# Selection stage of a hybrid decoder layer: scores two tiles ahead, extremes early, unit steps spread, copies at once

## The chip, the cores and the metric

The kernel runs on all eight cores of one Trainium2 chip, one program with other data on each, and the cores don't speak to each other. The metric is the device time in microseconds of the slowest core. TensorE is PE in the profile, VectorE DVE, ScalarE ACT, GpSimd POOL, and SyncE SP.

## The reference

One layer of a decoder, on two prompts of 4096 tokens and eight sample tokens. What matters here is the selection of keys and the attention over them (B batches, T queries; heads and projections are left out):

```python
s = jnp.einsum('bthd,bsd->bths', q_idx, k_idx, preferred_element_type=jnp.float32) * (IDX_DIM ** -0.5)
score = jnp.einsum('bths,bth->bts', jax.nn.relu(s), w_idx.astype(jnp.float32))      # 16 index heads
score = jnp.where(admissible[None], score, -jnp.inf)                                # causal
_, idx = lax.top_k(score, top_k)                                                    # 256 keys per query
s = jnp.einsum('btkgd,btskd->btkgs', q, k_sel, ...) * (HEAD_DIM ** -0.5)            # 8 heads, 2 kv heads
p = jax.nn.softmax(jnp.where(valid[:, :, None, None, :], s, -jnp.inf), axis=-1)
o = jnp.einsum('btkgs,btskd->btkgd', p, v_sel)
```

Beside it lie the projections (u, z_a and z_b among them), a gMLP branch on v, and an output projection with a residual and a norm.

## The kernel before

Cores 0 to 3 share the first prompt and cores 4 to 7 the second. Each core takes eight blocks of 128 queries of its prompt, chosen so that block i sees at most 4(i + 1) key blocks of 128. The program runs in stages: keys and values of all 32 key blocks (`kv_mm`, 0 to 220 us); index queries and queries of its own 1024 tokens (`proj`, to 464 us); the selection stage (to 1206 us); the v branch; the gates and branch projections; the output projection. Nothing orders the engines but the semaphores: each engine has its own list of instructions, written by hand in `pe_program`, `act_program`, `dve_program`, `pool_program` and `sp_program`, and does them strictly in the order written.

**The selection stage** works on query blocks i = 0 to 7. TensorE does, in this order: `idx_block(0)`, `idx_block(1)`, attention 0, `idx_block(2)`, attention 1, and so on to `idx_block(7)`, attention 6, the tail, attention 7.

- `idx_block(i)` (TensorE L887, ScalarE L1224) has 8(i + 1) pairs. A pair is `idx_scores` (L844, two matmuls of 512 columns into two banks of 0 to 3), a relu of both banks on ScalarE (L1190), and, every second pair, `idx_sum` (L860), which sums relus into bank 4. After eight pairs ScalarE copies 512 columns of scores out (`score_copy`, L1222). The scores of pair m + 2 are issued before the sum of pair m.
- Between the pairs TensorE does work that fills its gaps: 24 units of the u, z_b and z_a projections, 16 steps each (`fill_step`, L882 and L883). `units` (L424) says how many lie in each index block, `steps_at` (L433) at which pairs; the remaining seven are the tail, between attention 6 and 7. ScalarE empties a unit's two banks with `unit_out` (L1213), SP sends it to a spill tensor.
- VectorE makes the threshold of block i from its scores. `setup` (L1582) adds the causal penalty to the last 512 columns, takes maximum and minimum (L1590, L1594, L1596) and makes a bracket (L1569 to L1579). `iterate` (L1604 to L1609) counts the scores above the middle of the bracket, 16 times. `mask` (L1619) writes `negm`, which attention i waits for.
- Attention i has two groups of four heads, g = 0 and 1, and 4(i + 1) tiles in each. A tile is `att_scores` (L948 and L949, into bank 1 or 3 in turn), an exp on ScalarE (`exps`, L1205, into one of three PT buffers) and `att_pv` (L965, four matmuls of 129 columns into banks 5 and 6, or 7 and 4). TensorE issues the scores of one tile ahead of the PV of the tile before:

```python
att_scores(i, g, kb)          # waits for the exp of tile n - 2
if kb >= 1:
    att_pv(i, g, kb - 1)      # waits for its exp
```

- A group ends with `normalise` on VectorE (L1626, L1631), `att_out` on TensorE (L973, four transposes) and `out_copy` on VectorE (L1637). For g = 0, `att_out` stands behind the third tile of g = 1; for g = 1, it stands at pair 7 of the index block that follows, and `out_copy` behind two more iterations of the next block. Between the normalisations VectorE does iterations of block i + 1, so that it is not idle during attention i.

SP's queue begins with x of block 0, g_in, x of blocks 1 to 3 and some small loads (L441 to L456); POOL's begins with the eight pieces of wkvki (L509). `kv_mm(0)` waits for these pieces one after the other.

## Time and profile before

| what | value |
|---|---|
| time, median of 3 runs | 1788.0 us (1787.96 to 1792.42) |
| the profiled execution's own time | 1802.7 us |
| its slowest span (core 6) | 1801.7 us |
| spans of die 0 (cores 0 to 3), of die 1 (medians) | 1784.6 us, 1801.2 us |
| mean granted TensorE clock, die 0 and die 1 | 0.970, 0.956 |
| busy on the slowest core: PE, DVE, ACT, POOL | 89%, 49%, 41%, 9% |
| chain of waits that ended last: PE, DVE, ACT, issue | 76%, 8%, 7%, 5% |

A span goes from a core's first to its last instruction. The granted clock is 1 at 2.4 GHz and 0.5 at 1.2 GHz. Busy PE counts matmuls that overlap, with ends that are modelled, so starts are the surer reading: the distance from one start to the next of the same kind is what something costs. A row of a timeline ends, in brackets, with the time for which the engine was idle before it, and with what ended this.

### The profile page before, as it was taken

The numbers are of one execution on the slowest core, as the hardware profiler recorded it, in microseconds if no ns is written. First come the engines' busy times: TensorE is split into PE (matmuls) and PEld (weight loads), VectorE is DVE, ScalarE is ACT, GpSimd is POOL, SyncE is SP. The second block draws the span as 40 slices with busy tenths as digits, with TensorE's granted clock in tenths as the row PEclk, the third lists the DMA queues.
The fourth block names the chain that finished last, engine by engine and source line by source line (L and its number), as shares of the span: only waits on it lengthen the run. The fifth ranks groups of instructions, "written<-read, shape, count | busy, mean of one in ns | idle before, by whom it ended". The sixth has DMA issues, their size and how long they took to land.

```text
span 1801.7 us, 29633 instructions; the slowest of 8 cores (1782.6 to 1801.7 us)
## 1 busy us (share of the span) xinstructions
PE 1602.6 (89%) x10778; PEld 747.3 (41%) x10778; DVE 890.3 (49%) x1487; ACT 747.0 (41%) x1099; POOL 157.4 (9%) x311
## 2 busy tenths in 40 slices
PE   2999988999867888888988888899799999999998
PEld 1666544444323333333333333344344444444443
DVE  2777610036776675867668659318811111111233
ACT  2667512100656777887869861451010110000111
POOL 1223311000100000000000001000001111010000
PEclk9999999999979999999999998998788999999999
DMA  9687546432211102020100103923046764443342
GB/s 238 226 260 242 145 73 105 71 59 48 32 35 36 36 10 44 8 47 1 36 19 19 36 1 63 197 55 78 13 76 109 122 118 85 71 71 53 141 163 94
DMA packets 41675, 150.33 MB, mean 83 GB/s; under 512 B 5672, under 2 KB 6203, under 8 KB 35134
## 3 DMA queue, kind: packets, MB, share of 16 engines
q0 software_dynamic: 28032, 89.68, 26.8%
q1 hardware_dynamic: 13504, 58.76, 10.2%
q8 instruction: 92, 1.51, 0.3%
q14 instruction: 47, 0.39, 0.1%
HBM read 194.01 MB, written 25.18 MB: 122 GB/s over the span
## 4 chain that ended last, share of the span: by engine, by line
PE 76%; DVE 8%; ACT 7%; issue 5%; DMA 2%; POOL 1%; DVEq 0%; ACTq 0%; POOLq 0%
PE psall L804 22%; PE psall L882 10%; PE psall L1089 7%; PE psall L1080 7%; PE psall L678 6%; PE psall L844 6%; PE psall L965 5%; PE psall L949 3%; PE psall L948 3%; ACT arena L1205 2%; PE psall L860 2%; DVE arena L1604 2%; DMA arena<-wkvki 2%; ACT arena L1190 2%; PE psall L679 2%
## 5 line engine op out<-in xcount | busy, mean ns | idle before, releaser
L804 PE MATMUL psall<-arena 128*128 128x512 bf16 x1824 | 450.6, 383 | 1.7 <-DVE arena L1383 1.2
L1604 DVE TENSOR_SCALAR_CACHE_REDUCE arena<-arena 128x512 uint8<-128x512 f32 (+7 forms) x128 | 334.2, 2611 | 13.5 <-DVE arena L1609 0.3
L1190 ACT ACTIVATE arena<-psall 128x1024 bf16<-128x1024 f32 x288 | 282.3, 1026 | 50.5 <-PE psall L844 49.8
L882 PE MATMUL psall<-arena 128*128 128x512 bf16 x768 | 212.7, 387 | 25.4 <-DVE arena L1637 12.7
L1205 ACT ACTIVATE arena<-psall 128x512 bf16<-128x512 f32 x288 | 170.1, 597 | 88.5 <-PE psall L949 82.1
L844 PE MATMUL psall<-arena 128*128 128x512 bf16 x576 | 173.4, 386 | 23.2 <-ACT arena L1190 18.9
L1756 DVE TENSOR_TENSOR arena<-psall,arena 128x512 f32<-128x512 f32 x64 | 41.2, 686 | 294.5 <-PE psall L1081 294.5
L678 PE MATMUL psall<-arena 128*128 128x512 bf16 x512 | 147.2, 387 | 19.7 <-DMA arena<-wkvki 9.2
L965 PE MATMUL psall<-arena 128*128 128x129 bf16 x1152 | 114.6, 223 | 49.0 <-ACT arena L1205 38.6
L804 PEld LDWEIGHTS psall<-arena 128*128 128x128 bf16 x1824 | 116.9, 97 | 89.5 <-issue 18.4
L1273 ACT ACTIVATE arena<-psall 128x512 f32<-128x512 f32 x32 | 19.1, 597 | 317.5 <-PE psall L811 317.5
L811 PE MATMUL psall<-arena 128*128 128x1 bf16 x891 | 148.5, 167 | 0.0
L965 PEld LDWEIGHTS psall<-arena 128*128 128x128 bf16 x1152 | 73.1, 98 | 170.5 <-issue 166.6
L811 PEld LDWEIGHTS psall<-arena 128*128 128x128 bf16 x891 | 86.7, 97 | 110.2 <-issue 12.2
L1089 PE MATMUL psall<-arena 128*128 128x512 bf16 (+1 forms) x576 | 126.3, 382 | 3.5 <-DVE arena L1767 3.5
L1080 PE MATMUL psall<-arena 128*128 128x512 bf16 x512 | 125.7, 386 | 0.0
L948 PE MATMUL psall<-arena 128*128 128x512 bf16 x288 | 112.5, 391 | 10.5 <-DVE arena L1619 10.5
L679 PE MATMUL psall<-arena 128*128 128x128 bf16 x512 | 113.6, 222 | 0.0
L949 PE MATMUL psall<-arena 128*128 128x512 bf16 x288 | 112.7, 391 | 0.0
L882 PEld LDWEIGHTS psall<-arena 128*128 128x128 bf16 x768 | 54.2, 97 | 103.4 <-issue 62.8
L1089 PEld LDWEIGHTS psall<-arena 128*128 128x128 bf16 (+1 forms) x576 | 55.7, 97 | 73.8 <-issue 6.4
L678 PEld LDWEIGHTS psall<-arena 128*128 128x128 bf16 x512 | 50.7, 99 | 84.5 <-issue 29.9
(281 smaller groups left out, 1761.5 us busy)
## 6 DMA issues: line engine op xcount, KB each, us to landing
arena<-x_all SPq DMA_DIRECT2D x40, 1024.0 KB, 7.1
arena<-wfm POOLq DMA_DIRECT2D x80, 512.0 KB, 5.8
arena<-wout POOLq DMA_DIRECT2D x16, 512.0 KB, 5.8
y_own<-arena POOLq DMA_DIRECT2D x8, 1024.0 KB, 4.2
spill<-arena SPq DMA_DIRECT2D x24, 256.0 KB, 5.7
arena<-spill SPq DMA_DIRECT2D x3, 2048.0 KB, 14.1
knew<-arena POOLq DMA_DIRECT2D x32, 128.0 KB, 4.0
vnew<-arena POOLq DMA_DIRECT2D x32, 128.0 KB, 5.5
```

The costliest lines, as they stand in the source:

```text
L678: pe.matmul(ps[bKV][:, 0:512], lhsT=htb3[:, c, :], rhs=Wk3[:, c, 0:512], start=(c == 0), stop=(c == 15))
L804: pe.matmul(ps[pa + hf][:, 0:512], lhsT=w3[:, c, :], rhs=hT3[:, c, hf * 512:(hf + 1) * 512], start=(c == 0), stop=(c == 15))
L811: ins = pe.matmul(ps[6][:, scol:scol + 1], lhsT=w3[:, c, :], rhs=hsT[:, c:c + 1], start=(c == 0), stop=(c == 15))
L844: ins = pe.matmul(ps[pa + u][:, 0:512], lhsT=qiT[:, t8 * 128:(t8 + 1) * 128], rhs=kiT_all[:, cols], start=True, stop=True)
L882: pe.matmul(ps[banks[hf]][:, 0:512], lhsT=w3[:, c, :], rhs=hT3[:, c, hf * 512:(hf + 1) * 512], start=(c == 0), stop=(c == 15))
L949: pe.matmul(ps[bk][:, 0:512], lhsT=negm[:, kb * 128:(kb + 1) * 128], rhs=identB4, start=False, stop=True).then_inc(att_pe.sem, att_pe.up(( ...
L965: ins = pe.matmul(acc, lhsT=pt[:, u * 128:(u + 1) * 128], rhs=v4[:, kb, g, 0:129], start=(kb == 0 and u % 2 == 0), stop=(kb == nkb - 1), s ...
L1080: pe.matmul(ps[4 + hf][:, 0:512], lhsT=w3[:, c, :], rhs=src3[:, c, hf * 512:(hf + 1) * 512], start=(c == 0), stop=(c == 7))
L1089: ins = pe.matmul(ps[banks[gi]][0:nparts, 0:512], lhsT=lhs_fn(c), rhs=v3(wo[gi][c // 4], 4)[:, c % 4, :], start=(c == 0), stop=(c == 15))
L1190: act.activation(out=Rb[n % 4], in_=psall[:, pa * 512:(pa + 2) * 512], func=AF.Relu).then_inc(idx_act.sem, idx_act.up(n))
L1205: act.activation(out=PT[n % 3], in_=ps[1 + 2 * (n % 2)][:, 0:512], func=AF.Exp, scale=SCALE).then_inc(att_act.sem, att_act.up(n))
L1604: v = done(dve.tensor_scalar(out=jnk3[:, 0:span], in0=accs[i % 2][:, 0:span], scalar1=TC[:, k:k + 1], scalar2=None, op0=ALU.is_ge, op1=ALU ...
```

## The change

- `att_scores` uses three banks, `SB = (1, 3, 2)`, and waits for the exp of three tiles before; the loop issues the scores of tile k + 2 before the PV of tile k, across the two groups. `att_out(i, 0)` stands before the last tile's PV.
- `setup` takes maximum and minimum of all columns but the last 512 as soon as the copy of the last but one group of scores is there, and the maximum of the last 512 by itself.
- `units` has 2 in place of 1 for index block 1, so 6 units are left for the tail. `steps_at` spreads the steps of a block from its third pair (m = 2) on, with two empty places after each unit but the last.
- `att_out(i - 2, 1)` stands at pair 0 of `idx_block(i)`, and the wait for its copy at pair 2. On VectorE both `out_copy` follow the second `normalise`; before the normalisations stand 2 and 3 iterations in place of 1 and 3.
- SP loads x of blocks 1, 2 and 3 only when pieces 1, 4 and 7 of wkvki have landed.
- The sample row's denominators go to bank 0 in place of bank 2, which attention now uses.

```diff
@@ -275,6 +275,7 @@
     rmax = bs[:, 66:67]
     rmin = bs[:, 67:68]
     rmin2 = bs[:, 68:69]
+    rmax2 = bs[:, 71:72]
     lo0 = bs[:, 69:70]
     w0 = bs[:, 70:71]
     thr = bs[:, 72:80]
@@ -412,6 +413,8 @@
     def attn_tiles(i):
         return [(i, g, kb) for g in range(2) for kb in range(4 * (i + 1))]
 
+
+    SB = (1, 3, 2)
     obank = ((5, 6), (7, 4))
     atiles = [t for i in range(OWN) for t in attn_tiles(i)]
     anum = {t: n for n, t in enumerate(atiles)}
@@ -421,7 +424,7 @@
 
 
 
-    units = [0, 1, 2, 2, 3, 3, 3, 3]
+    units = [0, 2, 2, 2, 3, 3, 3, 3]
     tail_unit = sum(units)
 
     def unit_block(f):
@@ -432,10 +435,12 @@
 
     def steps_at(i, m):
 
-        first, n, npairs = 16 * sum(units[:i]), 16 * units[i], 8 * (i + 1)
-        if m < 8:
-            return range(0)
-        return range(first + n * (m - 8) // (npairs - 8), first + n * (m - 7) // (npairs - 8))
+
+        first, n, npairs = 16 * sum(units[:i]), max(0, 18 * units[i] - 2), 8 * (i + 1)
+        if m < 2:
+            return []
+        v = range(n * (m - 2) // (npairs - 2), n * (m - 1) // (npairs - 2))
+        return [first + 16 * (x // 18) + x % 18 for x in v if x % 18 < 16]
 
 
     def sp_program(sp):
@@ -448,6 +453,9 @@
         load_x(0)
         sp.dma_start(out=gbc, in_=g_in_d.partition_broadcast(128)).then_inc(in_const[1].sem, in_const[1].up("gbc"))
         for p in range(1, NX):
+
+            w = (1, 4, 7)[p - 1]
+            sp.wait_ge(in_wkvki[w].sem, in_wkvki[w].at(0))
             load_x(p)
         sp.dma_start(out=qrel, in_=qrel_d).then_inc(in_const[0].sem, in_const[0].up("qrel"))
         sp.dma_start(out=kposb, in_=kpos_d.partition_broadcast(128)).then_inc(in_const[3].sem, in_const[3].up("kpos"))
@@ -894,9 +902,9 @@
                     idx_scores(i, *pairs[m + 2])
                 if j % 2 == 1:
                     idx_sum(i, kg, j)
-                if m == 7 and i >= 2:
+                if m == 0 and i >= 2:
                     att_out(i - 2, 1)
-                if m == 8 and i >= 2:
+                if m == 2 and i >= 2:
 
                     pe.wait_ge(att_dve.sem, att_dve.at((i - 2, 1, "c")))
                 if i == 0:
@@ -936,15 +944,20 @@
                               start=(g == 0 and h == 0), stop=False, skip_group_check=True)
                 pe.matmul(acc, lhsT=Vxs[:, g * 128:(g + 1) * 128], rhs=Pbs[0:1, 16 + 4 * g:20 + 4 * g], start=False, stop=True, skip_group_check=True)
             for h in range(2):
-                pe.matmul(ps[2][:, 0:8], lhsT=ones_b, rhs=Pbs[:, 8 * h:8 * h + 8], start=(h == 0), stop=False)
-            pe.matmul(ps[2][:, 0:8], lhsT=ones_b[0:1, :], rhs=Pbs[0:1, 16:24], start=False, stop=True).then_inc(smp_pe.sem, smp_pe.up("PV"))
+                pe.matmul(ps[0][:, 8:16], lhsT=ones_b, rhs=Pbs[:, 8 * h:8 * h + 8], start=False, stop=False, skip_group_check=True)
+            pe.matmul(ps[0][:, 8:16], lhsT=ones_b[0:1, :], rhs=Pbs[0:1, 16:24], start=False, stop=True,
+                      skip_group_check=True).then_inc(smp_pe.sem, smp_pe.up("PV"))
 
         def att_scores(i, g, kb):
             n = anum[(i, g, kb)]
-            bk = 1 + 2 * (n % 2)
+            t = n - anum[(i, 0, 0)]
+            bk = SB[t % 3]
             tok = slice(i * 128, (i + 1) * 128)
-            if n >= 2:
-                pe.wait_ge(att_act.sem, att_act.at(n - 2))
+            if t >= 3:
+                pe.wait_ge(att_act.sem, att_act.at(n - 3))
+            if t == 2 and i == OWN - 1:
+
+                pe.wait_ge(fill_act.sem, fill_act.at((23, 1)))
             pe.matmul(ps[bk][:, 0:512], lhsT=kT3[:, g, kb * 128:(kb + 1) * 128], rhs=qT3[:, 4 * g:4 * g + 4, tok], start=True, stop=False)
             pe.matmul(ps[bk][:, 0:512], lhsT=negm[:, kb * 128:(kb + 1) * 128], rhs=identB4, start=False,
                       stop=True).then_inc(att_pe.sem, att_pe.up(("s", n)))
@@ -999,16 +1012,17 @@
                 sample_scores()
             if i == 2:
                 sample_pv()
-            for g in range(2):
-                if i == 0 and g == 1:
+            tiles = attn_tiles(i)
+            for t in tiles[:2]:
+                att_scores(*t)
+            for k, t in enumerate(tiles):
+                if k + 2 < len(tiles):
+                    att_scores(*tiles[k + 2])
+                att_pv(*t)
+                if i == 0 and k == 3:
                     sample_kT()
-                for kb in range(4 * (i + 1)):
-                    att_scores(i, g, kb)
-                    if kb >= 1:
-                        att_pv(i, g, kb - 1)
-                    if g == 1 and kb == 2:
-                        att_out(i, 0)
-                att_pv(i, g, 4 * (i + 1) - 1)
+                if k == len(tiles) - 2:
+                    att_out(i, 0)
 
 
         def vb_mm(i):
@@ -1202,7 +1216,7 @@
                 act.wait_ge(att_pe.sem, att_pe.at(("s", n)))
                 if n >= 3:
                     act.wait_ge(att_pe.sem, att_pe.at(("pv", n - 3)))
-                act.activation(out=PT[n % 3], in_=ps[1 + 2 * (n % 2)][:, 0:512], func=AF.Exp, scale=SCALE).then_inc(att_act.sem, att_act.up(n))
+                act.activation(out=PT[n % 3], in_=ps[SB[(n - anum[(i, 0, 0)]) % 3]][:, 0:512], func=AF.Exp, scale=SCALE).then_inc(att_act.sem, att_act.up(n))
 
         def unit_out(f):
 
@@ -1581,9 +1595,14 @@
 
         def setup(i):
             ac = accs[i % 2]
-            span = 512 * (i + 1)
             last = slice(i * 512, (i + 1) * 512)
             pn = pen[:, (i % 2) * 512:(i % 2 + 1) * 512]
+            if i > 0:
+
+                dve.wait_ge(score_act.sem, score_act.at(gnum[(i, i - 1)]))
+                dve.tensor_reduce(out=rmax2, in_=ac[:, 0:i * 512], axis=AX.X, op=ALU.max)
+                v = done(dve.tensor_reduce(out=rmin2, in_=ac[:, 0:i * 512], axis=AX.X, op=ALU.min))
+                dve.wait_ge(self_dve.sem, v)
             dve.wait_ge(score_act.sem, score_act.at(gnum[(i, i)]))
             v = done(dve.tensor_tensor(out=ac[:, last], in0=ac[:, last], in1=pn, op=ALU.add))
             dve.wait_ge(self_dve.sem, v)
@@ -1591,12 +1610,12 @@
             dve.wait_ge(self_dve.sem, v)
             v = done(dve.scalar_tensor_tensor(out=ac[:, last], in0=pn, scalar=-2.0, in1=ac[:, last], op0=ALU.mult, op1=ALU.add))
             dve.wait_ge(self_dve.sem, v)
-            v = done(dve.tensor_reduce(out=rmax, in_=ac[:, 0:span], axis=AX.X, op=ALU.max))
+            v = done(dve.tensor_reduce(out=rmax, in_=ac[:, last], axis=AX.X, op=ALU.max))
+            dve.wait_ge(self_dve.sem, v)
             if i > 0:
-                v = done(dve.tensor_reduce(out=rmin2, in_=ac[:, 0:i * 512], axis=AX.X, op=ALU.min))
+                dve.tensor_tensor(out=rmin, in0=rmin, in1=rmin2, op=ALU.min)
+                v = done(dve.tensor_tensor(out=rmax, in0=rmax, in1=rmax2, op=ALU.max))
                 dve.wait_ge(self_dve.sem, v)
-                v = done(dve.tensor_tensor(out=rmin, in0=rmin, in1=rmin2, op=ALU.min))
-            dve.wait_ge(self_dve.sem, v)
             bracket()
 
         def iterate(i, k):
@@ -1646,19 +1665,14 @@
 
         setup(0)
         for i in range(OWN):
-            if i >= 1:
-                iterate_to(i, k_of[i] + 2)
-                out_copy(i - 1, 1)
             iterate_to(i, NIT)
             mask(i)
             if i + 1 < OWN:
                 setup(i + 1)
             for g in range(2):
                 if i + 1 < OWN:
-                    iterate_to(i + 1, k_of[i + 1] + (1 if g == 0 else 3))
+                    iterate_to(i + 1, k_of[i + 1] + 2 + g)
                 normalise(i, g)
-                if g == 0:
-                    out_copy(i, 0)
                 if (i, g) == (1, 0):
 
                     dve.wait_ge(smp_act.sem, smp_act.at("P"))
@@ -1667,10 +1681,11 @@
                         smp_dve.sem, smp_dve.up("P"))
                 if (i, g) == (2, 0):
                     dve.wait_ge(smp_pe.sem, smp_pe.at("PV"))
-                    v = done(dve.reciprocal(out=rds, in_=ps[2][:, 0:8]))
+                    v = done(dve.reciprocal(out=rds, in_=ps[0][:, 8:16]))
                     dve.wait_ge(self_dve.sem, v)
                     dve.tensor_tensor(out=oaTs, in0=ps[0][:, 0:8], in1=rds, op=ALU.mult).then_inc(smp_dve.sem, smp_dve.up("oaTs"))
-        out_copy(OWN - 1, 1)
+            for g in range(2):
+                out_copy(i, g)
 
 
         def layernorm(src, dst, sidx, nparts, tmp, event, free):
```

TensorE, the start of attention 6. L948 and L949 are the scores, L965 the PV, 128x129 each; the waits in brackets are semaphores (att_act: an exp; mask_dve: the mask). Before:

```order
L948 MATMUL psall<-arena 128x512 [waits idx_act,mask_dve,att_act]
L949 MATMUL psall<-arena 128x512
L948 MATMUL psall<-arena 128x512 [waits att_act]
L949 MATMUL psall<-arena 128x512
L965 MATMUL psall<-arena 128x129 [waits att_act,att_dve,fill_act]
L965 MATMUL psall<-arena 128x129 x3
L948 MATMUL psall<-arena 128x512 [waits att_act]
L949 MATMUL psall<-arena 128x512
```

and after the change, where L961 and L962 are the scores and L978 the PV:

```order
L961 MATMUL psall<-arena 128x512 [waits idx_act,mask_dve]
L962 MATMUL psall<-arena 128x512
L961 MATMUL psall<-arena 128x512
L962 MATMUL psall<-arena 128x512
L961 MATMUL psall<-arena 128x512
L962 MATMUL psall<-arena 128x512
L978 MATMUL psall<-arena 128x129 [waits att_act,att_dve,fill_act]
L978 MATMUL psall<-arena 128x129 x3
L961 MATMUL psall<-arena 128x512 [waits att_act]
L962 MATMUL psall<-arena 128x512
```

Three tiles of scores now stand ahead of the first PV, and from then on two are in flight ahead of each.

TensorE, `idx_block(7)` around the transposes of attention 5's second group (L973 before, L986 after; L844 and L852 are index scores, L860 and L868 sums). Before, at pairs 7 and 8:

```order
L860 MATMUL psall<-arena 32x512 [waits idx_act]
L860 MATMUL psall<-arena 32x512 x3
L973 MATMUL psall<-arena 128x128 [waits att_dve]
L973 MATMUL psall<-arena 128x128 x3
L844 MATMUL psall<-arena 128x512 [waits idx_act]
L844 MATMUL psall<-arena 128x512
L844 MATMUL psall<-arena 128x512 [waits att_dve,idx_act]
L844 MATMUL psall<-arena 128x512
L860 MATMUL psall<-arena 32x512 [waits idx_act,score_act]
```

and now at pairs 0 and 1:

```order
L852 MATMUL psall<-arena 128x512 [waits idx_act]
L852 MATMUL psall<-arena 128x512
L852 MATMUL psall<-arena 128x512 [waits idx_act]
L852 MATMUL psall<-arena 128x512
L986 MATMUL psall<-arena 128x128 [waits att_dve]
L986 MATMUL psall<-arena 128x128 x3
L852 MATMUL psall<-arena 128x512 [waits idx_act]
L852 MATMUL psall<-arena 128x512
L868 MATMUL psall<-arena 32x512 [waits idx_act,score_act,att_dve]
L868 MATMUL psall<-arena 32x512 x3
```

The wait for VectorE's normalisation (att_dve) now stands behind three pairs of scores, and ahead of the first sum.

VectorE, from mask 6 to the bracket of block 7. Before:

```order
L1619 TENSOR_SCALAR arena<-arena 128x3584 [waits self_dve,att_pe]
L1588 TENSOR_TENSOR arena<-arena 128x512 [waits score_act]
L1590 TENSOR_REDUCE arena<-arena 128x1 [waits self_dve]
L1592 SCALAR_TENSOR_TENSOR arena<-arena 128x512 [waits self_dve]
L1594 TENSOR_REDUCE arena<-arena 128x1 [waits self_dve]
L1596 TENSOR_REDUCE arena<-arena 128x1
L1598 TENSOR_TENSOR arena<-arena 128x1 [waits self_dve]
```

and after the change:

```order
L1638 TENSOR_SCALAR arena<-arena 128x3584 [waits self_dve,att_pe]
L1603 TENSOR_REDUCE arena<-arena 128x1 [waits score_act]
L1604 TENSOR_REDUCE arena<-arena 128x1
L1607 TENSOR_TENSOR arena<-arena 128x512 [waits self_dve,score_act]
L1609 TENSOR_REDUCE arena<-arena 128x1 [waits self_dve]
L1611 SCALAR_TENSOR_TENSOR arena<-arena 128x512 [waits self_dve]
L1613 TENSOR_REDUCE arena<-arena 128x1 [waits self_dve]
L1616 TENSOR_TENSOR arena<-arena 128x1 [waits self_dve]
L1617 TENSOR_TENSOR arena<-arena 128x1
```

Two reductions moved ahead of the wait for the last group of scores (the second score_act), a maximum over the last 512 columns and a second small operation were added behind it.

## Rows read from the trace of the kernel before

**Rows 1.** Spans and granted clock of the cores: core 3.
```profile
core 3: 1786.1 us, clock 0.970
```

**Rows 2.** Core 3, rounds 0 to 7: length; busy PE, PEld, DVE, ACT, POOL; clock; DMA.
```profile
505.20:557.90 52.70, 43.21 (x258) 16.89 (x258) 35.52 (x89) 33.96 (x41) 0.54 (x1) 0.88 0.10 18
557.90:621.80 63.90, 53.66 (x339) 20.98 (x338) 45.47 (x91) 47.66 (x61) 2.18 (x3) 0.95 0.14 26
621.80:701.30 79.50, 68.31 (x457) 27.88 (x457) 54.62 (x90) 60.56 (x77) 1.95 (x3) 1.00 0.16 31
701.30:796.20 94.90, 83.22 (x539) 33.25 (x538) 64.94 (x89) 74.08 (x94) 2.78 (x3) 0.96 0.13 26
796.20:902.90 106.70, 93.71 (x619) 36.99 (x618) 74.56 (x88) 86.48 (x111) 1.61 (x3) 0.98 0.12 23
902.90:1023.70 120.80, 107.36 (x699) 41.88 (x698) 84.52 (x88) 99.43 (x129) 1.61 (x3) 0.99 0.11 21
1023.70:1144.20 120.50, 100.13 (x682) 46.52 (x680) 94.36 (x88) 44.15 (x74) 6.49 (x13) 0.92 0.31 55
1144.20:1206.00 61.80, 53.33 (x384) 23.77 (x384) 1.42 (x5) 42.87 (x72) 0.97 (x2) 0.97 0.57 133
```

**Rows 3.** Timeline in attention 5: start, duration, engine, line, idle before.
```profile
920.45 0.39 PE L965 MATMUL psall<-arena 128*128 128x129 bf16 x4
920.67 0.38 PE L948 MATMUL psall<-arena 128*128 128x512 bf16 x1
920.89 0.38 PE L949 MATMUL psall<-arena 128*128 128x512 bf16 x1
921.42 0.60 ACT L1205 ACTIVATE arena<-psall 128x512 bf16<-128x512 f32 x1 [0.23 <-PE psall L949]
922.16 0.39 PE L965 MATMUL psall<-arena 128*128 128x129 bf16 x4
```

**Rows 4.** Timeline at the start of attention 2: the first two exps.
```profile
623.88 1.08 ACT L1205 ACTIVATE arena<-psall 128x512 bf16<-128x512 f32 x2
```

**Rows 5.** Timeline in index block 7: seven relus; two sums, with steps between.
```profile
950.08 6.76 ACT L1190 ACTIVATE arena<-psall 128x1024 bf16<-128x1024 f32 x7 [1.12 <-PE psall L844]
...
976.32 0.40 PE L860 MATMUL psall<-arena 128*32 128x512 bf16 x4
978.53 0.40 PE L860 MATMUL psall<-arena 128*32 128x512 bf16 x4
```

**Rows 6.** Timeline of TensorE: the tail's first matmuls.
```profile
1089.74 1.01 PE L882 MATMUL psall<-arena 128*128 128x512 bf16 x2 [10.81 <-DVE arena L1637]
```

**Rows 7.** Timeline of VectorE: setup 7, and two iterations of block 7.
```profile
1024.07 0.69 DVE L1588 TENSOR_TENSOR arena<-arena 128x512 f32<-128x512 f32 x1 [14.16 <-ACT arena L1222]
1030.79 3.88 DVE L1596 TENSOR_REDUCE arena<-arena 128x1 f32<-128x3584 f32 x1
1036.71 4.48 DVE L1604 TENSOR_SCALAR_CACHE_REDUCE arena<-arena 128x4096 uint8<-128x4096 f32 x1
...
1130.92 4.48 DVE L1604 TENSOR_SCALAR_CACHE_REDUCE arena<-arena 128x4096 uint8<-128x4096 f32 x1
1136.13 4.48 DVE L1604 TENSOR_SCALAR_CACHE_REDUCE arena<-arena 128x4096 uint8<-128x4096 f32 x1
```

**Rows 8.** Groups of VectorE by shape, 440 to 1215: counting passes at 1024 columns.
```profile
L1604 DVE TENSOR_SCALAR_CACHE_REDUCE arena<-arena 128x1024 uint8<-128x1024 f32 x16 | 20.4, 1277 | 1.6
```

**Rows 9.** Timeline of TensorE: the first matmul of attention 0.
```profile
505.24 0.58 PE L948 MATMUL psall<-arena 128*128 128x512 bf16 x1 [9.78 <-DVE arena L1619]
```

**Rows 10.** Timeline of TensorE: the last wait for wkvki in block 0.
```profile
46.45 0.59 PE L678 MATMUL psall<-arena 128*128 128x512 bf16 x1 [3.97 <-DMA arena<-wkvki]
```

**Rows 11.** Core 3, busy us and clock in two short stretches.
```profile
30.00:35.00 5.00, 1.75 (x11) 0.71 (x10) 2.69 (x3) 1.91 (x3) 0.00 (x0) 0.85 1.07 245
909.00:910.00 1.00, 1.00 (x6) 0.42 (x4) 1.00 (x2) 0.35 (x1) 0.00 (x0) 0.50 0.53 180
```

**Rows 12.** Core 6, a stretch of the branch projections.
```profile
1300.00:1350.00 50.00, 50.00 (x275) 22.09 (x273) 13.29 (x22) 5.63 (x9) 4.24 (x8) 0.81 0.40 69
```

## The prediction

> **What bounds the kernel now.** I read the spans of the cores first. Core 3 spans 1786.1 us at a mean granted clock of 0.970 [rows 1]; the slowest core of this execution, on the other die, spans 1801.7. The execution's own time is 1802.7, its slowest span plus 1.0. The same 1.0 on core 3 gives 1787.1, and the median of the runs is 1788.0, so core 3 stands for an ordinary run. All durations below are from core 3. Savings are subtracted from 1788.0, or from 1802.7 for that execution.
>
> Second, the busy table by stretches. From 505 to 1206 us lie eight rounds [rows 2]: attention of block i and then the index scores of block i+2. Round 6 has seven u and z units in place of index scores, and round 7 is attention alone. Each row starts at an attention block; the eight add up to 700.8 us. TensorE is busy 82 to 89% of each; ScalarE comes nearest to it with 82% in round 5. Third, the timeline says why TensorE isn't full. A tile (two scores matmuls, then four PV matmuls) starts every 0.855 us: PV at 920.45 and, two tiles on, at 922.16. TensorE's own work in a tile is 0.22 for PV and 2 x 0.22 for the scores, 0.66. The rest is a round trip: scores issued at 920.67, exp from 921.42 to 922.02, its PV at 922.16, 1.49 us [rows 3]. With one tile of scores ahead and two banks, a tile costs (1.49 + 0.22) / 2 = 0.855.
>
> **Scores two tiles ahead, three banks.** With three tiles in flight the same round trip allows (1.49 + 0.22) / 3 = 0.57. TensorE's 0.66 is then the longer. ScalarE can follow: two exps with nothing between them take 1.08 for both, 0.48 apart [rows 4]. Three PT buffers suffice, since the PV that frees one ends before the exp that wants it has its scores. So I take 0.66 per tile and 2 to 3 us per block for the first exp with its table load. The wait between the two groups goes as well, because att_out(i, 0) moves to the last but one tile. Attention 5 takes 48 x 0.66 + 3 = 34.7 us.
>
> **u and z steps from the third pair.** Seven relus without unit steps take 6.76, 0.97 per pair, and ScalarE is the limit there. With a unit step per pair two pairs take 2.21 (976.32 to 978.53) [rows 5]. In the tail 112 steps took 54.5, from their first matmul to the end of round 6 [rows 2, 6], 0.487 each, so a pair without its step costs TensorE about 0.64. Before, the first eight pairs carry nothing and the rest too much. Now all from the third share, with two empty places after a unit, in which ScalarE empties its banks. Index blocks 2 to 5 then take 0.64 x pairs + 0.487 x steps + 2: 31, 38, 50, 55 us. For 6 and 7 ScalarE counts: 0.97 x pairs, the score copies, three units' outputs and a table load, 63 and 71.
>
> **Extremes early, and iterations.** Setup 7 runs from 1024.07 to 1036.71, with the maximum over 4096 columns ending by 1030.79 and the minimum over 3584 taking 3.88 [rows 7]. Early, both lie in the wait for the last score copy; one 512-wide maximum (0.69) and one small operation (0.16) take their place. That leaves 5.1, and some 1.3 of the early pair sticks out, since the copy that it waits for comes only about 6.6 before. An iteration at 4096 columns is 5.21 (1130.92 to 1136.13); it shrinks by 0.53 per 512 columns, to 2.02 at 1024 [rows 7, 8].
>
> **Output copies at once.** Before, TensorE stands 10.81 us ahead of the tail until VectorE has made two iterations and copied [rows 6]. Now the copies follow the normalisation directly, and 3 us of this remain. But att_out(i, 1) moves from pair 7 of the next index block to pair 0, behind five iterations instead of four. TensorE's queue is in order: the sum, the unit steps and all later scores stand behind it, and ScalarE runs dry after three relus. VectorE reaches that point at setup + 5 iterations + 2.4 for the normalisations: 19 us after mask 0 (6.6 of setup, nothing can be early there), then 20.3, 23.3, 26.1 and 30.2 from the start of rounds 1 to 4. TensorE with its faster attention would be there 6, 6.5, 4, 1.5 and 1 us sooner; in round 5 both arrive at 34.8.
>
> **The unit moved from the tail to index block 1** costs nothing: TensorE waits 9.78 us there for mask 0 [rows 9], and 16 steps take 7.8.
>
> **The sum by rounds**, before [rows 2] and now. Round 0: 52.7, now 49.2 (VectorE's 19.2, then 22 pairs and their steps, 30). Round 1: 63.9, now 57 (20.3 + 36.7). Round 2: 79.5, now 71.5 (23.3 + 48). Round 3: 94.9, now 80.6. Round 4: 106.7, now 93.2. Round 5: 120.8, now 105 (34.8 + 70). Round 6: 120.5, now 104, and here VectorE sets the end: 6.4 setup, 2 iterations, normalise at 21, 3 iterations, then attention's end, its normalisation and the copies by 43.5, 11 iterations (57.3) and the mask (2.9). TensorE's six units end some 13 us sooner, so the unit taken from the tail gives nothing more. Round 7: 61.8, now 46.5. The gains are 3.5, 6.9, 8, 14.3, 13.5, 15.8, 16.5 and 15.3, together 94.
>
> **Two terms beside it.** SP's loads of x: TensorE waits for the last piece of wkvki until 46.45 [rows 10], while the DMA engines are full at about 245 GB/s [rows 11]. Three x tiles of 1 MB moved wholly behind it would free 12.6 us; if the pieces don't land sooner, it is 0. Tile 3 now arrives after the last piece, with kpos and tiles 4 and 5 queued behind it, and TensorE wants it for its fourth block. Between the ends I take 6, as two of the three tiles still share the engines with later pieces. Against that stands the clock. Behind TensorE's wait at the head of attention 5 the granted clock was 0.50, the lower of its two levels (909 to 910) [rows 11], and there a tile is 1.3 us with any order. I count four new waits (heads of index blocks 2 to 4, mask 7) with 1.5 us each: 6 lost. The forecast is 1788.0 - 94 - 6 + 6 = **1694 us** (1708.7 against the execution's own 1802.7).
>
> The sample row's denominators move from bank 2 to bank 0, with the same instructions; that and the extra wait for unit 23 (long done by then) cost nothing. The work behind this stage is unchanged and moves up as a whole; the 0.4 us of one more copy at the end of attention 7 lies beside the v matmuls.
>
> **Rivals.** (A) The forecast: 64%, its own range 1678 to 1712.
> (B) ScalarE becomes the bound in attention. Each exp waits for a scores matmul, and if the 0.14 between an exp's end and the next step isn't hidden, a tile costs 0.60 + 0.13 = 0.73; 280 tiles x 0.07 = 20, and some 5 us more at the heads of the index blocks: 1719, range 1705 to 1740. For it: exps one at a time show an idle of 0.23 to 0.28 [rows 3]; against: the pair at 0.48 [rows 4]. 22%.
> (C) Denser matmuls pull the clock of a whole die down. On core 6 the mean granted clock was 0.81 from 1300 to 1350, with TensorE fully busy [rows 12], though it was above 0.9 in the selection rounds. At 0.81 a tile costs 0.81: 280 x 0.15 = 42, and 264 pairs with their steps some 0.2 more each, 53: 1789, no change. 5%. The Trainium skill (TensorE: Matmul & The Clock Gate, section on the HAM clock gate) describes a current limit that slows a whole die once three of its cores run dense matmuls; by that rule this change, which fills TensorE's gaps on all cores at once, is of the kind that is punished.
> (D) Slower. The waits put TensorE at its lower level and the attention tiles stay there: 1.31 against 0.66, 280 x 0.65 = 182, 1876. It decides against the change when over half of the tiles (94 of 182) run so. Against it: rounds 0 to 7 show means of 0.88 to 1.00 with longer gaps than will be left [rows 2]. 3%.
> The other 6% is spread, above all on gains between (B) and (C), from 1740 to 1780.
>
> **How the numbers follow.** A measurement here can tell 0.3%, 5.4 us. (A), (B) and the spread are faster, (C) mostly the same, (D) slower: 0.92, 0.04, 0.04. The range holds (A) and most of (B), and takes the start from 0 to 12.6: 1674 to 1726, which leaves out 2 in 10.
>
> **What would show it.** PV groups 0.66 apart in attention, exps at 0.6 or less; attention 5 near 35 us; waits of TensorE for the normalisation at the heads of index blocks 2 to 4 of 6, 6.5 and 4 us, none from 7 on; a wait of 10 to 15 us for mask 7 and 3 in place of 10.81 ahead of the tail; wkvki complete by about 38. The forecast is wrong if tiles stay above 0.73, if VectorE's masks are late from round 2 on, or if the clock in rows like these falls under 0.9.

## The result, and the profile after

The changed kernel takes 1728.9 us (median of 4 runs, 1728.4 to 1731.5) against 1789.0 for the kernel before on the same chip: ratio 0.9664, interval 0.9647 to 0.9681. The prediction was 1694, with a range up to 1726, so the result lies 34.9 above the forecast and 2.9 above the range. The direction came as said, and so did the steps in attention; over a third of the expected gain did not.

One thing is needed to read the numbers below. The experiments ran on four chips, on which the kernel before takes 1802 to 1803 us (medians) in place of 1789.0. In most executions there, as in the profiled one of the kernel before, one or more pairs of cores (0 and 1, 2 and 3, and so on) fall to a mean granted clock of 0.81 in two stretches between 1120 and 1385 us, behind the stage that is changed, and end some 15 us later, or 40 where a further stretch follows; the time is that of the slowest core, so the ratios carry this. The stage itself, from the first scores of attention 0 to the last scores of attention 7, has none of it, and is the same on all eight cores to between 1 and 6 us. So I compare its length, the median over the cores of the profiled execution: 699.8 before, 639.2 after. It carries over from chip to chip: e7 differs from the changed kernel only ahead of attention 7, and its rounds 0 to 6 on core 0 are within 0.2 us of the rows below.

Core 0 of the kernel after, busy time by stretches, rounds 0 to 7 (columns as in [rows 2]: length, busy PE, PEld, DVE, ACT, POOL, granted clock, DMA share, GB/s):
```profile
502.65:557.60 54.95, 42.49 (x257) 17.50 (x259) 38.04 (x93) 35.06 (x43) 2.02 (x4) 0.84 0.30 54
557.60:619.00 61.40, 50.11 (x331) 21.88 (x337) 47.43 (x93) 47.39 (x61) 2.20 (x3) 0.94 0.14 27
619.00:698.50 79.50, 68.93 (x448) 29.72 (x458) 55.88 (x92) 61.38 (x77) 1.62 (x3) 0.94 0.17 31
698.50:787.10 88.60, 78.19 (x529) 35.36 (x538) 66.17 (x91) 75.51 (x95) 1.62 (x3) 0.96 0.15 28
787.10:885.80 98.70, 88.80 (x607) 39.67 (x618) 75.86 (x90) 86.34 (x111) 1.62 (x3) 0.97 0.13 25
885.80:995.20 109.40, 98.45 (x686) 44.23 (x698) 85.09 (x90) 99.33 (x129) 1.62 (x3) 0.98 0.12 23
995.20:1097.60 102.40, 82.86 (x623) 45.30 (x634) 87.78 (x89) 46.34 (x78) 6.96 (x13) 0.93 0.46 80
1097.60:1142.10 44.50, 43.45 (x365) 26.95 (x373) 0.99 (x4) 38.21 (x64) 0.00 (x0) 0.94 0.51 132
```
The last row ends at the last scores, where that of [rows 2] ends just ahead of the last PV. The last PV comes here at
```profile
1143.22 0.39 PE L978 MATMUL psall<-arena 128*128 128x129 bf16 x4
```
so like for like round 7 takes 45.6. Against [rows 2] round 0 has grown by 2.3 us, round 2 is unchanged, and the gain grows to 11.4 in round 5, 18.1 in round 6 and 16.2 in round 7. The clock column tells part of it: 0.84 in round 0 where it was 0.88, 0.94 in round 2 where it was 1.00.

Timeline of core 0, attention 5, TensorE and ScalarE:
```profile
902.88 2.57 ACT L1219 ACTIVATE arena<-psall 128x512 bf16<-128x512 f32 x4
903.01 0.38 PE L962 MATMUL psall<-arena 128*128 128x512 bf16 x1
903.22 0.39 PE L978 MATMUL psall<-arena 128*128 128x129 bf16 x4
903.45 0.38 PE L961 MATMUL psall<-arena 128*128 128x512 bf16 x1
903.67 0.38 PE L962 MATMUL psall<-arena 128*128 128x512 bf16 x1
903.88 0.39 PE L978 MATMUL psall<-arena 128*128 128x129 bf16 x4
```
The PV groups start 0.66 apart (903.22, 903.88) in place of 0.855 [rows 3], and four exps run back to back in 2.57. TensorE is now the engine that sets the pace: nothing is left between its matmuls.

Timeline of core 0, TensorE: the wait at the head of index block 3, the wait for mask 7, and TensorE's wait for relus behind a unit's output in index block 4, with ScalarE's rows there:
```profile
578.36 0.58 PE L986 MATMUL psall<-arena 128*128 128x128 bf16 x4 [4.96 <-DVE arena L1650]
...
1097.57 0.59 PE L961 MATMUL psall<-arena 128*128 128x512 bf16 x1 [14.07 <-DVE arena L1638]
```
```profile
660.05 1.28 ACT L1227 ACT_TABLE_LOAD   x1 [1.18 <-PE psall L891]
661.35 1.08 ACT L1227 ACTIVATE arena<-psall 128x512 bf16<-128x512 f32 x2
662.32 1.95 ACT L1204 ACTIVATE arena<-psall 128x1024 bf16<-128x1024 f32 x2
663.49 1.01 PE L852 MATMUL psall<-arena 128*128 128x512 bf16 x2 [3.13 <-ACT arena L1204]
```
ScalarE waits 1.18 for the unit's last matmul, loads a table (1.28), empties two banks (1.08) and only then comes back to the relus. TensorE has two pairs of scores in its banks, finds the next two places empty by the change's own table, and stands 3.13. Two short stretches behind such waits, same columns as above:
```profile
578.00:584.00 6.00, 5.64 (x23) 1.75 (x24) 5.05 (x10) 2.86 (x3) 0.00 (x0) 0.50 0.00 0
584.00:590.00 6.00, 5.84 (x37) 2.31 (x36) 4.72 (x11) 4.86 (x7) 0.00 (x0) 0.98 0.01 3
663.00:669.00 6.00, 5.51 (x20) 1.44 (x20) 5.31 (x9) 4.01 (x6) 0.00 (x0) 0.50 0.47 109
```
After a wait of 4.96, and after one of 3.13, TensorE runs some 6 us at its lower level: 23 and 20 matmuls in place of 37. Such a wait costs more than its own length.

### The profile page after: what moved, and what is told of

It reads as the page before. It is cut to its first block, busy times and chain, and to the rows that moved or that the text cites. A ratio compares the mean times of both kernels' runs of the same rounds, so it can differ in the third digit from the quotient of the medians.

```text
span 1728.0 us, 29645 instructions; the slowest of 8 cores (1721.9 to 1728.0 us)
## 1 busy us (share of the span) xinstructions
PE 1545.1 (89%) x10778; PEld 757.3 (44%) x10778; DVE 892.1 (52%) x1501; ACT 748.5 (43%) x1100; POOL 157.5 (9%) x311
## 4 chain that ended last, share of the span: by engine, by line
PE 75%; DVE 12%; issue 4%; ACT 4%; DMA 2%; POOL 1%; DVEq 0%; SPq 0%; ACTq 0%; POOLq 0%
PE psall L812 23%; PE psall L1103 7%; PE psall L890 7%; PE psall L852 7%; PE psall L1094 7%; PE psall L686 6%; DVE arena L1623 5%; PE psall L978 3%; PE psall L961 3%; PE psall L962 3%; PE psall L868 3%; DMA arena<-wkvki 2%; PE psall L687 2%; ACT arena L1204 1%; PE psall L658 1%
## 5 line engine op out<-in xcount | busy, mean ns | idle before, releaser
L852 PE MATMUL psall<-arena 128*128 128x512 bf16 x576 | 178.6, 395 | 35.2 <-ACT arena L1204 33.4
L686 PE MATMUL psall<-arena 128*128 128x512 bf16 x512 | 144.8, 383 | 14.6 <-ACT arena L1147 10.8
L812 PEld LDWEIGHTS psall<-arena 128*128 128x128 bf16 x1824 | 116.3, 96 | 86.9 <-issue 3.6
L819 PEld LDWEIGHTS psall<-arena 128*128 128x128 bf16 x891 | 85.1, 96 | 106.9 <-issue 1.4
L978 PE MATMUL psall<-arena 128*128 128x129 bf16 x1152 | 113.7, 222 | 16.0 <-ACT arena L1219 15.6
L978 PEld LDWEIGHTS psall<-arena 128*128 128x128 bf16 x1152 | 88.2, 99 | 87.0 <-issue 27.2
L961 PE MATMUL psall<-arena 128*128 128x512 bf16 x288 | 111.6, 387 | 16.1 <-DVE arena L1638 16.1
L962 PE MATMUL psall<-arena 128*128 128x512 bf16 x288 | 111.8, 388 | 0.0
L890 PEld LDWEIGHTS psall<-arena 128*128 128x128 bf16 x768 | 55.2, 98 | 79.7 <-issue 37.4
L686 PEld LDWEIGHTS psall<-arena 128*128 128x128 bf16 x512 | 50.4, 98 | 77.3 <-issue 21.7
```

The source lines that it names most:

```text
L686: pe.matmul(ps[bKV][:, 0:512], lhsT=htb3[:, c, :], rhs=Wk3[:, c, 0:512], start=(c == 0), stop=(c == 15))
L812: pe.matmul(ps[pa + hf][:, 0:512], lhsT=w3[:, c, :], rhs=hT3[:, c, hf * 512:(hf + 1) * 512], start=(c == 0), stop=(c == 15))
L819: ins = pe.matmul(ps[6][:, scol:scol + 1], lhsT=w3[:, c, :], rhs=hsT[:, c:c + 1], start=(c == 0), stop=(c == 15))
L852: ins = pe.matmul(ps[pa + u][:, 0:512], lhsT=qiT[:, t8 * 128:(t8 + 1) * 128], rhs=kiT_all[:, cols], start=True, stop=True)
L890: pe.matmul(ps[banks[hf]][:, 0:512], lhsT=w3[:, c, :], rhs=hT3[:, c, hf * 512:(hf + 1) * 512], start=(c == 0), stop=(c == 15))
L962: pe.matmul(ps[bk][:, 0:512], lhsT=negm[:, kb * 128:(kb + 1) * 128], rhs=identB4, start=False, stop=True).then_inc(att_pe.sem, att_pe.up(( ...
```

## The experiments

The table has all kernels, with the median over the cores of the stage in the profiled execution, and the time's ratio to the kernel before. The diffs below are against the changed kernel, where nothing else is said.

| kernel | stage, us | ratio (interval) |
|---|---|---|
| before | 699.8 | 1 |
| the change | 639.2 | 0.9664 (0.9647 to 0.9681), first chip |
| e1_no_gap | 633.9 | 0.9627 (0.9610 to 0.9645) |
| e2_steps_back | 636.5 | 0.9654 (0.9634 to 0.9675) |
| e3_copies_back | 643.9 | 0.9686 (0.9669 to 0.9704) |
| e4_scores_only | 648.0 | 0.9728 (0.9707 to 0.9749) |
| e5_x_at_once | 639.1 | 0.9813 (0.9800 to 0.9827) |
| e6_extremes_late | 651.8 | 0.9783 (0.9720 to 0.9846) |
| e7_keep_busy | 638.3 | 0.9651 (0.9638 to 0.9665) |
| e8_fewer_early | 623.5 | 0.9646 (0.9586 to 0.9706) |
| e9_even_fewer | 613.4 | 0.9546 (0.9499 to 0.9593) |
| e10_tail_seven | 610.7 | 0.9498 (0.9486 to 0.9511) |
| e11_tail_eight | 610.0 | 0.9495 (0.9483 to 0.9508) |
| e12_seven_busy | 610.3 | 0.9494 (0.9482 to 0.9507) |
| e13_block5_bare | 623.8 | 0.9557 (0.9506 to 0.9609) |
| e14_split_apart | 617.4 | 0.9527 (0.9492 to 0.9562) |
| e15_split_even | 610.5 | 0.9483 (0.9451 to 0.9516) |

All are faster than the kernel before; the intervals of e5 and e6 hold 0.98, so for these two it is open whether they are 2% faster. Stages that differ by less than 1 us are the same here.

### The parts of the change, one after the other

**e1_no_gap**: unit steps from the third pair on, but evenly, without the two empty places.
```diff
-        first, n, npairs = 16 * sum(units[:i]), max(0, 18 * units[i] - 2), 8 * (i + 1)
+        first, n, npairs = 16 * sum(units[:i]), 16 * units[i], 8 * (i + 1)
         if m < 2:
-            return []
-        v = range(n * (m - 2) // (npairs - 2), n * (m - 1) // (npairs - 2))
-        return [first + 16 * (x // 18) + x % 18 for x in v if x % 18 < 16]
+            return range(0)
+        return range(first + n * (m - 2) // (npairs - 2), first + n * (m - 1) // (npairs - 2))
```


> The changed kernel with the two empty places behind each unit taken out: the unit steps still begin at the third pair and are spread evenly. Theory G (the empty places starve TensorE: behind a unit it has nothing but two pairs of scores, and waits 3.1 us at a block's first unit and 1.5 at the others, while ScalarE loads the table, empties the banks and does two relus): a step of the next unit fills part of it, the longest such wait falls from 3.1 to about 1.4 as in the kernel before, and the time falls from 1729 to 1715 to 1722. Rival K (the index blocks are long only because of stretches at the lower clock): the wait changes its name from the relu to the emptied bank and the time stays within 1726 to 1732.

Stage 633.9: the empty places cost 5.3 us, less than the 7 to 14 of theory G and more than rival K allows. Timeline of its core 1 at the first output of index block 4:
```profile
657.82 0.86 PE L889 MATMUL psall<-arena 128*128 128x512 bf16 x2 [1.40 <-ACT arena L1226]
```
The wait is now 1.40, for the unit's output itself, in place of 3.13 for a relu: the next unit's first step stands in TensorE's queue ahead of the scores, and once the output is done the step is work for TensorE while ScalarE does its relus. Not everywhere: in index block 6 waits of 3.13 and 1.85 for a relu stay (832.27 and 854.92 on the same core).

**e2_steps_back**: the whole of steps_at as before (steps from the ninth pair).
```diff
-        if m < 2:
+        if m < 8:
...
+        return range(first + n * (m - 8) // (npairs - 8), first + n * (m - 7) // (npairs - 8))
```


> The changed kernel with the unit steps back at pair 8 and later, without empty places; all else as changed. My prediction priced the spread at 17 to 25 us over index blocks 2 to 7, which would make this 1746 to 1754. Theory G: the spread gained and the empty places took it back, so this is 1729 to 1738.

Stage 636.5: both expectations fell, as this was to be as slow as the change or slower. Against e1 the even spread gains 2.6, against the change the old table is 2.7 faster. Spreading the steps as the change does it, with the empty places, is a small loss.

**e3_copies_back**: e2, and the output copies, both att_out and the iterations as before.
```diff
-                if m == 0 and i >= 2:
+                if m == 7 and i >= 2:
                     att_out(i - 2, 1)
...
-                if k == len(tiles) - 2:
+                if t[1:] == (1, 1):
                     att_out(i, 0)
...
-                    iterate_to(i + 1, k_of[i + 1] + 2 + g)
+                    iterate_to(i + 1, k_of[i + 1] + (1 if g == 0 else 3))
```


> The changed kernel with the unit steps back at pair 8 and also the transposes at pair 7, the copies and the 1 and 3 iterations back where they were. By the prediction's prices the copies at once save some 8 us ahead of the tail, of which the end, mask 7, gets 5, and cost waits at the heads of index blocks 2 to 4. If both balance, this equals the kernel with only the steps back, within 4 us; 10.8 us of waiting ahead of the tail return, and the wait for mask 7 shrinks from 14 to about 10. Rival: the waits at the heads weigh more (15 us in all), and this is 8 us or more faster than with only the steps back.

Stage 643.9, so copies at once, with the moves of att_out and of the iterations that belong to them, are worth 7.4; they don't balance as expected, and the rival had the sign wrong. Ahead of the tail TensorE waits 10.63 again (core 1). Steps from the third pair with att_out in pair 7 could not be tried alone: a step's column sum keeps an accumulation open in the bank that att_out(i, 1) writes, so the two parts of the change belong together.

**e4_scores_only**: the kernel before, with the scores two tiles ahead over three banks and the sample row's denominators in bank 0, which this needs, and nothing else. `att_out(i, 0)` stays behind the second PV of g = 1, where it was. The diff is against the kernel before.
```diff
+            tiles = attn_tiles(i)
+            for t in tiles[:2]:
+                att_scores(*t)
+            for k, t in enumerate(tiles):
+                if k + 2 < len(tiles):
+                    att_scores(*tiles[k + 2])
+                att_pv(*t)
...
+                if t[1:] == (1, 1):
                     att_out(i, 0)
```


> The kernel before with one part of the change alone: scores two tiles ahead over three banks (with the sample row's denominators in bank 0, which this needs). Worked out by rounds: 30 us less in rounds 0 to 5, 12 in round 6, 15 in round 7, so 1789 - 57 = 1732, range 1727 to 1740, and PV groups 0.66 apart. That would leave 0 to 8 us for all other parts together. Rival, the prediction's shares: scores 62, the other parts 32 and more, which would put this at 1740 to 1755 once what mask 7 hides is taken off.

Stage 648.0: this part alone gives 51.8 of the 60.6 us, near the 57 expected, and the rival fell. All the rest of the change together gives 8.8. Taken out one at a time, the other parts give 7.4 (e3), 12.6 (e6, below) and -2.7 (e2), together 17.3, so they overlap in part.

**e5_x_at_once**: SP's loads of x without their waits.
```diff
-            w = (1, 4, 7)[p - 1]
-            sp.wait_ge(in_wkvki[w].sem, in_wkvki[w].at(0))
```


> The changed kernel (0.9664 of before, 1728.9) without SP's three waits between its loads of x, so that the tiles are issued at once, as before. Theory: the waits bring the start of the selection stage forward by about 2.6 us and do nothing behind it, so this gives 1731.5, ratio 0.968. The prediction's own term (6 us) asks for 1735, 0.970. Rival: the start is set by ScalarE and the first x tiles, and the waits are worth nothing: 1729, 0.9664. The last wait for a piece of wkvki should move by 3 to 6 us.

The stage is the same, 639.1, and starts at 504.0 in the mean over the cores, 501.2 with the waits and 504.6 before. TensorE waits for the last piece of wkvki until 45.70 again (core 0). That piece lands at 45.6 here and at 34.8 in the change, 10.8 us sooner, and a quarter of that reaches the stage. So the theory holds, 2.8 us. Over all kernels the fourteen with the waits start the stage at 499.6 to 501.3 in the mean over their cores, the three without them at 503.8 to 504.6: 3.8 apart. Against the rest stands x tile 1, which SP now issues later. ScalarE's wait for it and TensorE's wait for VectorE's normalisation of it, before (core 3) and in the change (core 0):
```profile
20.34 1.91 ACT L1107 ACTIVATE arena<-arena 128x2048 bf16<-128x2048 f32 x1 [8.88 <-DMA arena<-x_all]
25.60 1.86 PE L650 MATMUL psall<-arena 128*128 128x128 bf16 x16 [6.93 <-DVE arena L1301]
```
```profile
28.75 1.91 ACT L1121 ACTIVATE arena<-arena 128x2048 bf16<-128x2048 f32 x1 [17.03 <-DMA arena<-x_all]
34.00 1.86 PE L658 MATMUL psall<-arena 128*128 128x128 bf16 x16 [15.33 <-DVE arena L1315]
```
The tile comes 8.4 us later, and TensorE does nothing until 34.00, by when nearly all the weights are there.

The ratio says something else, 0.9813; the spans of this execution's cores and the granted clock show where the time lies:
```profile
core 3: 1766.5 us, clock 0.935
core 4: 1726.9 us, clock 0.964
```
and busy time and clock behind the stage, core 0, then core 4, in two places:
```profile
1250.00:1300.00 50.00, 49.34 (x269) 22.18 (x273) 7.74 (x12) 3.87 (x8) 5.81 (x11) 0.81 0.56 95
```
```profile
1250.00:1300.00 50.00, 50.00 (x330) 23.85 (x329) 8.46 (x14) 4.34 (x8) 7.21 (x14) 1.00 0.63 112
```
```profile
1620.00:1750.00 130.00, 129.20 (x487) 53.19 (x495) 40.82 (x47) 19.66 (x25) 4.26 (x8) 0.81 0.30 112
```
```profile
1600.00:1715.00 115.00, 115.00 (x534) 51.35 (x533) 42.38 (x50) 19.66 (x25) 4.26 (x8) 1.00 0.35 132
```
In the first place 269 matmuls in place of 330; in the second, near the end, 3.7 a microsecond in place of 4.6. Pairs with the first alone end some 15 us late in the other runs; the second, which no other profiled execution has, makes it 40. All five executions of e5 took 1768 to 1769. Whether the removed waits have anything to do with this is not shown.

**e6_extremes_late**: setup as before, the full maximum and minimum behind the last score copy.
```diff
-                dve.wait_ge(score_act.sem, score_act.at(gnum[(i, i - 1)]))
-                dve.tensor_reduce(out=rmax2, in_=ac[:, 0:i * 512], axis=AX.X, op=ALU.max)
...
-            v = done(dve.tensor_reduce(out=rmax, in_=ac[:, last], axis=AX.X, op=ALU.max))
+            v = done(dve.tensor_reduce(out=rmax, in_=ac[:, 0:span], axis=AX.X, op=ALU.max))
```


> The changed kernel with the setup of before: maximum over the whole row and minimum over the part before the last 512 columns behind the last score copy. Theory: setup lies on the chain where TensorE waits for VectorE (heads of index blocks, mask 7), which grows by 1 to 5 us in each of four to six rounds; since rounds 3 to 5 hang on ScalarE and TensorE, only the heads and round 6 feel it: +8 us in all, 1737, ratio 0.971. Rival 1: the early pair saves little, since the copy that it waits for is late: +3, 1732, 0.968. Rival 2, the prediction's 5.1 in every round from 1 to 6: +20, 1749, 0.978.

Stage 651.8: early extremes are worth 12.6, more than the theory's 8 and less than the rival's 20. On core 4 rounds 1, 2, 4 and 5 grow by 2.7, 3.9, 3.8 and 1.9, the other rounds by less than 1: they count where TensorE waits for VectorE at the head of an index block. These waits, on core 4 of both, are 4.12, 5.99, 5.25, 2.03 and 0.78 in rounds 0, 1, 2, 4 and 5, in place of 2.88, 5.08, 2.10 and twice none.

### Is idle time paid twice?

**e7_keep_busy**: 52 matmuls into a bank that nobody reads, in the wait for mask 7; nothing of the output depends on them.
```diff
                 for s in range(16 * tail_unit, 16 * 24):
                     fill_step(s)
+                pe.wait_ge(att_act.sem, att_act.at(anum[(i - 1, 1, 4 * i - 1)]))
+                for u in range(52):
+                    pe.matmul(ps[3][:, 0:512], lhsT=ident, rhs=identB4, start=True, stop=True)
```


> The changed kernel with 52 matmuls of 512 columns added behind the tail's last unit step, into bank 3 that nobody reads then, in the 14 us that TensorE waits for mask 7. They take 11.3 us and end before the mask. The output doesn't depend on them. Theory (idle time is paid twice, once as a wait and once as the lower clock behind it): round 7 follows at the full level from its first tile, its attention falls from 44.5 to 42 to 43 us, the granted clock of that stretch rises from 0.94 to 0.99 or more: 1727, ratio 0.9654. Rival: the clock behind a wait doesn't depend on what TensorE did in it: round 7 stays at 44.5, 0.9664; or the added work costs power and the clock falls elsewhere: slower than 0.9664.

Core 0, attention 7, columns as above:
```profile
1092.00:1135.10 43.10, 41.18 (x365) 26.23 (x373) 0.99 (x4) 38.21 (x64) 0.00 (x0) 1.00 0.44 130
```
Clock 1.00 in place of 0.94, 43.1 us in place of 44.5, and mask 7 comes at the same time. The theory holds: 1.4 us of that round came from what TensorE had not done before it. The added matmuls are no work of the kernel; they only fill the wait.

**e8_fewer_early**: one iteration less ahead of each normalisation in rounds 0 to 3.
```diff
-                    iterate_to(i + 1, k_of[i + 1] + 2 + g)
+                    iterate_to(i + 1, k_of[i + 1] + (2 if i >= 4 else 1) + g)
```


> The changed kernel with one iteration less ahead of each normalisation in rounds 0 to 3 (1 and 2 in place of 2 and 3); rounds 4 to 6 as they are. Theory: TensorE's waits at the heads of index blocks 3 to 5 (6 places, 15.1 us in all, the longest 4.96) shrink by two iterations each, 4 to 8 us, to almost nothing, and VectorE has room for them later, since no mask from 1 to 6 is waited for: 8 to 10 us less, with the clock pulses behind those waits gone too: 1720, ratio 0.961. Rival: the waits shrink but ScalarE's units set these blocks anyway: 1727, 0.965. Rival 2: the masks of rounds 1 to 3 come late in place of it: no gain, 0.967.

Stage 623.5, 15.7 less, against 8 to 10 expected. Core 0, rounds 0 to 2:
```profile
500.60:549.60 49.00, 38.97 (x255) 16.55 (x260) 38.01 (x93) 33.77 (x41) 0.54 (x1) 0.97 0.34 60
549.60:603.70 54.10, 47.52 (x331) 21.31 (x337) 45.81 (x92) 47.19 (x61) 2.20 (x3) 1.00 0.16 30
603.70:679.60 75.90, 67.41 (x448) 29.54 (x458) 57.37 (x94) 61.13 (x77) 1.61 (x3) 0.96 0.17 32
```
Rounds 0 and 1 are shorter by 6.0 and 7.3. TensorE's waits for the normalisations were 2.94 (end of attention 0), 2.88 (head of index block 2) and 4.96 (head of index block 3); now they are 1.67, 2.10 and 0.38. The clock went from 0.84 to 0.97 and from 0.94 to 1.00. So 4.6 us of wait less give 7.3 us in round 1, and 2.1 less give 6.0 in round 0. The iterations were made up later without any mask of rounds 1 to 6 coming late. How much of the 15.7 is wait and how much clock no run tells apart: these waits and those of index blocks 4 and 5 shrink by 9.5 in all, and (1 - clock) x length, which is the most that the lower clock can cost, by 12.8 in rounds 0 to 2.

### Putting the gains together

**e9_even_fewer**: e1 and e8 in one kernel.
```diff
+        first, n, npairs = 16 * sum(units[:i]), 16 * units[i], 8 * (i + 1)
...
+                    iterate_to(i + 1, k_of[i + 1] + (2 if i >= 4 else 1) + g)
```


> The changed kernel with both edits that gained: unit steps spread without the two empty places, and one iteration less ahead of each normalisation of rounds 0 to 3. Attention starts to attention's end was 640 us in the changed kernel, 631 with the steps alone (core 1) and 624 with the iterations alone (core 0). Theory: they act at different waits (behind a unit's output; at an index block's head), so they add up: 640 - 9 - 16 = 615 us. Rival: they share the same slack of ScalarE's relus, then 620 or more.

Stage 613.4: they add up, and a little more (5.3 and 15.7 apart, 25.8 together).

**e10_tail_seven**: e9, and one unit moved from index block 7 to the tail.
```diff
-    units = [0, 2, 2, 2, 3, 3, 3, 3]
+    units = [0, 2, 2, 2, 3, 3, 3, 2]
```


> As e9_even_fewer, and one unit moved from index block 7 to the tail (seven units there, TensorE waits 14.07 us for mask 7 and a unit takes 7.8). Theory: ScalarE's queue sets rounds 4 and 5, a unit there costs its two outputs, a table load and the idle ahead of them, about 4.5 us, and mask 7 still comes last in round 6: round 5 falls by 4 to 5 us, round 6 stays at 102.4, the wait for mask 7 falls to 6. Stage: 4 us less than e9_even_fewer, 611. Rival: round 6 grows by 2 or more, since ScalarE's seventh output or the steps collide with something: no gain.

Stage 610.7, 2.7 less than e9. Round 6 stays at 102.4, with 6.76 left of the wait for mask 7, as expected. Index block 7 went from 74.5 to 71.0 on core 0, 3.5 in place of the 4 to 5 expected; attention 5 is as long as in e9 there. Core 0, rounds 1, 2 and 5:
```profile
546.80:600.60 53.80, 48.67 (x340) 21.43 (x340) 45.51 (x92) 47.24 (x61) 2.25 (x4) 1.00 0.16 30
600.60:672.10 71.50, 66.03 (x457) 29.22 (x457) 57.76 (x94) 60.48 (x77) 1.57 (x3) 1.00 0.18 34
...
855.20:962.40 107.20, 95.86 (x650) 41.18 (x649) 84.73 (x90) 97.95 (x127) 1.08 (x2) 0.97 0.08 16
```

**e11_tail_eight**: e9 with eight units in the tail.
```diff
+    units = [0, 2, 2, 2, 3, 3, 2, 2]
```


> As e9_even_fewer, with one unit less in each of index blocks 6 and 7 and eight in the tail. Theory: rounds 4 and 5 fall by 4 us each, and round 6 is then set by TensorE's eight units, 2 x 7.8 - 14.1 = 1.5 us later than mask 7, and by the last output: 3 to 4 us more: stage 610, no better than e10_tail_seven. Rival: mask 7 still ends last in round 6, stage 607.

Stage 610.0. The wait for mask 7 is gone, but attention 7 now waits 4.58 for ScalarE at its first tile and takes 49.6 in place of 43.5: on ScalarE the last unit's output (1.09) and some small activations with three table loads of 1.28 stand ahead of the first exp (1058.53 to 1063.97 on core 0). Moved work comes out where it went.

**e12_seven_busy**: e10 with 20 unread matmuls in the rest of the wait for mask 7.
```diff
+                for u in range(20):
+                    pe.matmul(ps[3][:, 0:512], lhsT=ident, rhs=identB4, start=True, stop=True)
```


> As e10_tail_seven, with 20 matmuls of 512 columns (4.3 us, into a bank that nobody reads, the output doesn't depend on them) in what is left of the wait for mask 7, some 6 us. Theory: with the wait down to 6 us the lower clock behind it costs still about 1.4 us, which the added matmuls give back: stage 1 to 1.5 us shorter than e10_tail_seven, attention 7 at 43.1 in place of 44.5. Rival: a wait of 6 us is too short to lower the clock: the two are the same.

Attention 7 takes 43.1 at a clock of 1.00, against 43.5 at 0.97, and the stage 610.3: 0.4 us, not 1.4. The clock behind a wait of 6.76 is 0.97 to begin with, so there is less to give back.

### What is left in rounds 3 to 5

**e13_block5_bare**: e9 with no unit steps in index block 5 and nine units in the tail.
```diff
+    units = [0, 2, 2, 2, 3, 0, 3, 3]
```


> As e9_even_fewer, but index block 5 has no unit steps and the tail has nine units. Round 3 was 85.8 there, attention 25.6 of it. Theory (prediction's own price of a pair without steps, 0.97, ScalarE as the bound): 48 x 0.97 + 6 score copies beside them, 50 with head and end, so round 3 takes 25.6 + 50 = 76, and the three units cost 10 there, more than the 4 to 5 that TensorE's room leaves. Rival: a bare pair is slower than 0.97 here since two pairs of banks alone set the pace of scores, relu and sums: round 3 stays above 80 and the units are nearly free. Round 6 grows by 9 to 13 us, its three more units being 23.4 and the wait for mask 7 14.1.

Round 3 takes 80.4 on core 1 against 85.8 in e9. It holds a new wait of 3.23 for mask 4, and attention 3 is 2.6 longer than in e9, at a clock of 0.88. Without both, index block 5 alone, from its first scores, on core 1 of e9 and then of e13:
```profile
700.35:760.80 60.45, 56.23 (x343) 20.97 (x341) 51.45 (x63) 52.69 (x59) 1.07 (x2) 0.97 0.14 27
```
```profile
703.27:752.51 49.24, 36.44 (x199) 8.95 (x196) 43.25 (x55) 47.96 (x53) 0.00 (x0) 1.00 0.00 1
```
Groups of ScalarE in that block of e13, from 702 to 752 (columns: line, engine, operation, names, shapes, count, busy and mean, idle before):
```profile
L1203 ACT ACTIVATE arena<-psall 128x1024 bf16<-128x1024 f32 x48 | 46.1, 1026 | 1.1 <-PE psall L851 1.1
L1235 ACT COPY arena<-psall 128x512 f32<-128x512 f32 x5 | 2.9, 580 | 0.0
```
ScalarE is idle for 1.1 of 50 us: without units it alone sets the block, 48 relus and the score copies, which don't lie beside them but in the same queue. Three units cost 11.2 there, where TensorE's share of them is 23.4: half of it is hidden. Of the 11.2 ScalarE's own extra work is 4.7 (52.69 against 47.96). The other 6.5 it is idle, mostly ahead of relus that wait for scores, with the unit steps now between the scores in TensorE's queue. So with units neither engine alone sets the block: of 60.45 us TensorE is busy for 56.2 and ScalarE for 52.7. The theory held for the block (50 said) and its units (10 said), and the rival fell; the round of 76 did not come, for the two reasons above. Round 6 grew by 7.8, to 110.2, somewhat less than said, and attention 7 has the 4.58 of e11 again.

**e14_split_apart** and **e15_split_even**: e10, with one relu between the two halves of a unit's output, with and without the two empty places.
```diff
                     relu(i, kg, j)
...
+                    for f in half:
+                        unit_out(f, (1,))
+                    half = [s // 16 for s in steps_at(i, 8 * kg + j - 1) if s % 16 == 15]
+                    for f in half:
+                        unit_out(f, (0,))
```


> As e10_tail_seven, with the two empty places back and a unit's two outputs of ScalarE separated by one relu (first half behind one relu, second half behind the next). The next unit's first step waits for each half apart. Theory: TensorE's wait at an output was 2.8 to 3.13 with both halves at once and a table load; with one half it is 1.08 less, 1.5 to 2.05, and 0 to 0.8 at units without the load, so that rounds 3 to 5 fall by 1 to 3 us each: stage 605. Rival: the stall is shared out and not shortened, since ScalarE is the limit there: 611.

> As e14_split_apart without the empty places. Theory: the next unit's first step comes at once and waits for the second half at its second matmul, a relu later (1.3 to 1.5 us): about as e10_tail_seven, 611, at best 608. Rival: better than e14_split_apart, since steps stay even: 604.

Stage 617.4 and 610.5. My theory of e14 fell: TensorE's waits at outputs went from 2.80 and 3.13 to 2.31 and 2.64 only, and rounds 1 to 3 are longer than in e10 (54.2, 75.7 and 86.4 against 53.7, 71.5 and 85.7, core 0). e15 equals e10: its rounds 4 and 5 are 0.8 and 2.9 shorter (core 0), its round 3 2.2 longer. The stall is shared out, not shortened. Between e14 and e15 lie the empty places alone: they cost 6.9 here, as they cost 5.3 in e1.

## Why the prediction missed

**Right.** The tile of attention: 0.66 was said, 0.66 measured, and attention 5 takes 34.6 to the next index scores against 34.7. Scores ahead alone gave 51.8 (e4); 288 tiles x 0.195 are 56.2 (the rivals' 280 leave out attention 0). VectorE's path at the heads of index blocks: 19.2, 20.3 and 23.3 us after the start of rounds 0 to 2 were said, 18.8, 20.8 and 23.0 measured. The waits there were said to be 6, 6.5, 4, 1.5 and 1 in rounds 0 to 4; they were 5.8 (in two pieces), 5.0, 2.2, 0.7 and none. Ahead of the tail 3 were said and 2.5 came, in two pieces. Round 6 (104 said, 102.4) and round 7 (46.5, 45.6 like for like); the wait for mask 7 (10 to 15 said, 14.07). Rival (C) did not come: no core of the changed kernel shows a stretch at 0.81. One of the forecast's own signs of being wrong did: the clock of round 0 is under 0.9 (0.84).

**Wrong: the index blocks.** The step that failed is "Index blocks 2 to 5 then take 0.64 x pairs + 0.487 x steps + 2", with its companion for blocks 6 and 7. (The list behind the formula, 31, 38, 50 and 55, doesn't follow it: it gives 33, 38, 51 and 56, and the sum by rounds goes by these.) Blocks 4 to 7 took 61.2, 61.3, 69.0 and 74.9 on core 0. Rounds 0 to 5 were forecast at 456.5 and took 492.5, 36 more. Three things are in it.
1. "Two empty places after a unit, in which ScalarE empties its banks" was written down as a cover; it is what leaves TensorE without work. 5.3 us in the stage (e1).
2. The heads of the index blocks. Their waits were forecast, but the work behind them was priced at full clock. Behind a wait of 3 to 5 us TensorE ran some 6 us at 0.50. One iteration less ahead of a normalisation gave 15.7 (e8), though the waits shrank by 9.5. The forecast did have a clock term, 6 us for four new waits, against the kernel before. But its prices by instruction, from rows at 1.00, stood against rows of before with means of 0.88 to 1.00 [rows 2]: it forecast away clock losses that the kernel before already had and the change kept. (1 - clock) x length over rounds 0 to 5 is 17 us in [rows 2] and 26 us in the rows after; in e9, with 468.0 for the six rounds, it is 8. It is the most that the lower clock can have cost, since part of it falls into waits.
3. What is left, 468.0 against 456.5, lies in rounds 3 to 5: 85.8, 97.4 and 110.9 in e9 (core 1), against 80.6, 93.2 and 105, while the rounds before are 4 shorter than forecast. A block that was priced by one engine, TensorE in block 5 and ScalarE in 6 and 7, is set by both in turn. In block 5 the formula gives 56 by TensorE, ScalarE is busy for 52.7, and the block took 60.4 (e13 and e9). In index block 4 of e10, at a clock of 1.00, four pairs with five steps take 4.88 (629.09 to 633.97), so 40 pairs 48.8, as the formula has it; the block took 53.2, so head, outputs and end are 4.4 where the formula has 2. In blocks 6 and 7 ScalarE is busy for 60.3 and 68.2, where 63 and 71 were said, and they took 68.1 and 74.6 (e9, core 1). What each of the small waits comes from I have not separated.

The Trainium skill (TensorE: Matmul & The Clock Gate, section on HAM oscillation) describes this pattern: a wait between short batches of matmuls lets the clock fall, and each batch then starts slow. The trace agrees, here for single waits between long stretches of work: 0.50 in 578 to 584 behind 4.96 us, and in e7, where another wait is filled, the clock behind it stays at 1.00.

**The start**: 6 us were said; 2.6 came on core 0 (505.24 to 502.65) and 3.4 in the mean over the cores, 2.8 of it from SP's waits (e5). The wait for the last piece of wkvki is gone, and the piece lands at 34.8 where 38 was said; but TensorE now waits 15.33 until 34.00 for x tile 1 and 3.48 for ScalarE until 39.35. The term was mis-sized by holding only the waits for weights to be on the path.

**The sum of the miss**: at the start 3.4 on core 0 (6 - 2.6), in the stage, to the last PV, 27.7 (640.5 against 700.8 - 94 + 6 = 612.8), from there to the last instruction 2.9 (583.0 against 580.1). But for rounding the 27.7 are the 36 of rounds 0 to 5, less the forecast's own 6 for the clock and the 2.5 by which rounds 6 and 7 came shorter. Start, stage and end are 34.0 of the 34.9; the rest is how far the medians lie above these cores' spans (2.7 now, 1.9 before). The last stretch but for its first matmuls, core 3 before and core 0 after:
```profile
1206.10:1786.10 580.00, 546.78 (x3248) 255.01 (x3248) 190.57 (x274) 69.10 (x113) 51.76 (x97) 0.98 0.42 93
```
```profile
1143.50:1726.20 582.70, 545.86 (x3184) 256.02 (x3244) 191.07 (x275) 69.08 (x113) 51.81 (x97) 0.97 0.43 93
```
The work is the same, TensorE's busy time too, within 1 us; the clock is 0.97 in place of 0.98. Which waits lowered it is open.

**The range** was too narrow on the slow side for this reason: rival (B) put ScalarE's limit into the attention tiles, where it isn't, with 5 us for the heads of the index blocks, and no case priced the time that TensorE and ScalarE lose to each other inside the index blocks. The clock stood in (A) and (B) with its 6 us alone. The width of the range came from (B) and the start, not from the index blocks.

## What to carry to other kernels

When the new time is built from prices of single instructions, build the old time in the same way first: what is missing there (here clock losses and handovers) will be missing in the new one too. A wait of TensorE can cost more than its length, since the work behind it may run at the lower clock (4.96 us of wait, then some 6 us at 0.50); so when a step is moved to an earlier place in an engine's queue, what must arrive there has to be moved earlier with it (one iteration less, 15.7 us). And a place left empty for one engine's sake is a hole in another's queue. Where two engines hand work to each other, neither one's busy time is the length. e10 and e15, with even steps, fewer early iterations and a unit more in the tail's wait, have a stage 29 us shorter than the change's, and a ratio to the kernel before of 0.950 and 0.948.

## What the runs showed of the hardware

Behind the stage pairs of cores fell to a mean granted clock of 0.81 and came back to 1.00 later, with TensorE busy for over 98% of both stretches (core 0 of e5: 0.81 in 1250 to 1300, 1.00 in 1350 to 1400). In the execution of e5 cores 0 to 3, 6 and 7 had it and 4 and 5 had not; which pairs have it changes from one execution to the next. On the first chip the changed kernel had it on no core in four executions, and the kernel before on cores 4 to 7 in the profiled one. Cores of e8 ended at about 1707, 1722 or 1747 with the same program.

The Trainium skill (TensorE: Matmul & The Clock Gate, section on the HAM clock gate) tells of a peak-current limit of 13/16 for a whole die that holds while the load lasts. The level agrees (0.81); here it takes pairs of cores of a die and not others, and it ends while the load goes on. A run of this kernel is read best from a stage's length on all cores, not from the slowest core's time.
